# Two slabs of cache rows, each one cache group with keys and values side by side, in place of one slab of keys and one of values

**Profile.** The page is one execution under the profiler, slowest core; times in us unless marked ns, Lnnn a source line. Parts: engine busy times, 40 slices in busy tenths (PEclk is TensorE's granted clock), DMA queues, the critical chain, the costliest instruction groups (busy, mean ns, idle before and its releaser), DMA issues.

```text
span 834.6 us, 6208 instructions; the slowest of 8 cores (827.6 to 834.6 us)
## 1 busy us (share of the span) xinstructions
PE 686.0 (82%) x2772; PEld 247.3 (30%) x2772; DVE 58.6 (7%) x167; ACT 39.9 (5%) x78; POOL 48.8 (6%) x106
## 2 busy tenths in 40 slices
PE   2999999995999999996878977777776777676765
PEld 0233333331344458332322222222222223222221
DVE  0010000010005210000020000000000000000002
ACT  0002000000002100000101100000000000000000
POOL 2038000000003010000000000000000000000000
PEclk9999999998899876997987878787799899989898
DMA  8999999999999999999999999999999999999995
GB/s 251 326 330 347 338 343 338 284 311 302 336 258 320 327 279 344 313 311 317 340 340 346 342 346 343 346 343 345 343 342 342 346 342 344 343 342 343 346 319 151
DMA packets 31222, 270.57 MB, mean 324 GB/s; under 512 B 8084, under 2 KB 10287, under 8 KB 14664
## 3 DMA queue, kind: packets, MB, share of 16 engines
q1 hardware_dynamic: 22972, 256.29, 92.3%
q0 software_dynamic: 3968, 12.30, 4.4%
q10 hardware_dynamic: 4256, 1.59, 1.2%
HBM read 264.23 MB, written 11.98 MB: 331 GB/s over the span
## 4 chain that ended last, share of the span: by engine, by line
DMA 54%; PE 44%; DVE 1%; issue 0%; SPq 0%
PE bank L809 43%; DMA raw<-in_w_f 38%; DMA raw<-in_w_pairs 9%; DMA raw<-in_w_out 4%; DMA raw<-in_w_f_tail 3%; PE bank L812 1%; DVE KT L702 0%; DVE Y L793 0%; DVE SA L686 0%; DVE U L786 0%; DVE STATS L775 0%; SPq L380 0%; DVE KT L701 0%; DVE VAR L782 0%; DVE MV L777 0%
## 5 line engine op out<-in xcount | busy, mean ns | idle before, releaser
L809 PE MATMUL bank<-raw,X1T 128*64 128x512 f32 x704 | 199.0, 718 | 57.3 <-DMA raw<-in_w_f 57.3
L809 PE MATMUL bank<-raw,XA 128*64 128x512 f32 (+3 forms) x480 | 165.6, 570 | 17.2 <-DMA raw<-in_w_pairs 17.2
L809 PE MATMUL bank<-raw,XQ 128*64 128x512 f32 x416 | 134.9, 660 | 11.6 <-DMA raw<-in_w_pairs 11.6
L809 PE MATMUL bank<-raw,HT 128*64 128x512 f32 x352 | 90.5, 658 | 35.1 <-DMA raw<-in_w_f 34.9
L809 PEld LDWEIGHTS bank<-raw,X1T 128*64 128x64 f32 x704 | 54.4, 160 | 192.3 <-issue 103.7
L809 PEld LDWEIGHTS bank<-raw,XA 128*64 128x64 f32 (+1 forms) x480 | 56.3, 159 | 116.3 <-issue 96.4
L809 PEld LDWEIGHTS bank<-raw,HT 128*64 128x64 f32 x352 | 30.4, 150 | 94.2 <-issue 91.6
L809 PEld LDWEIGHTS bank<-raw,XQ 128*64 128x64 f32 x416 | 33.4, 150 | 75.2 <-issue 59.8
L809 PE MATMUL bank<-raw,MIXT 128*64 128x512 f32 x128 | 33.4, 667 | 11.3 <-DMA raw<-in_w_out 11.3
L809 PE MATMUL bank<-raw,OAT 128*64 128x512 f32 x64 | 28.3, 594 | 0.0
L802 DVE TENSOR_TENSOR HP<-bank,SG 128x256 f32<-128x256 f32 x11 | 4.7, 425 | 265.6 <-ACT SG L569 265.6
(11 more groups left out here) (197 smaller groups left out, 241.1 us busy)
## 6 DMA issues: line engine op xcount, KB each, us to landing
raw<-in_w_f SPq DMA_DIRECT2D x64, 2048.0 KB, 32.6
raw<-in_w_pairs SPq DMA_DIRECT2D x20, 2048.0 KB, 25.9
raw<-in_w_gates SPq DMA_DIRECT2D x16, 2048.0 KB, 29.6
raw<-in_w_out SPq DMA_DIRECT2D x8, 2048.0 KB, 33.9
raw<-in_w_merge SPq DMA_DIRECT2D x6, 2048.0 KB, 26.5
raw<-in_w_kvqa SPq DMA_DIRECT2D x4, 1536.0 KB, 34.9
out_new_c<-in_c POOLq DMA_DIRECT2D x12, 384.0 KB, 8.7
raw<-in_c SPq DMA_DIRECT2D x4, 896.0 KB, 25.6
```

What stands on the lines that cost most here:

```text
L809: return nc.tensor.matmul(out, lhsT, rhs, start=start, stop=stop, **kw)
```

**Starting point.**

| what | before |
|---|---|
| time, median of 3 runs | 835.44 us (835.01 to 837.04) |
| the profiled execution: time, span of its slowest core | 836.4 us, 834.6 us |
| spans of the 8 cores | 827.6 to 834.6 us |
| TensorE busy, mean granted clock of that core | 686.0 us (82%), 0.892 |
| moved by DMA | 270.57 MB, mean 324 GB/s |
| DMA packets | 31,222, of them 4,377 from 2 KB to under 8 KB |
| chain that ended last | 54% DMA, 44% TensorE |

**Reference program.**

```python
def dilated_attention_step(q, k, v, cache, win, dil, rel_bias, h0):
    # cache: (DB, Lc, 2, H, Dh), axis 2: 0 = key, 1 = value
    kv_all = jnp.concatenate([cache, jnp.stack([k, v], axis=2)], axis=1)
    idx = lc + jnp.arange(t)[:, None] - jnp.arange(n_keys)[None, :] * dil
    kvg = jnp.take(kv_all, jnp.maximum(idx, 0), axis=1)
    s = jnp.einsum('bthd,btjhd->bhtj', q, kvg[:, :, :, 0]) * SCALE + bias[:, None, :]
    p, lse = softmax_weights(s, None)
    o = jnp.einsum('bhtj,btjhd->bthd', p, kvg[:, :, :, 1])
    return o, jnp.moveaxis(lse, 1, 2), kv_all[:, t:]

# in reference():
h = in_proj(x, w_in[l])                              # q, k, v of all groups, two gates
mix = (sigmoid(ga) * (oa @ w_oa) + sigmoid(gb) * (ob @ w_ob)) @ w_out
h = layer_norm(ALPHA * x + mix, ln1_g, ln1_b)
y = layer_norm(ALPHA * h + (silu(gate) * up) @ w_ffn_out, ln2_g, ln2_b)
```

**Patch.** The slabs now hold one group each: keys and values of a cache row lie side by side in DRAM, and four such rows (16,384 bytes) make one descriptor, for the load and for the store. Group 2's slab comes amid the chunks of the projection `G_KVQA`, group 3's where the keys' slab stood. Keys of group 2 are turned and copied earlier. Once group 2's keys are turned and stored, GpSimd copies group 3's values over them, so that group 3's slot comes free two chunks after its slab. Group 2's slot, with both groups' values, is held until the third chunk of the last gate. The values are multiplied there, within `sample_values`. The copies from DRAM to DRAM are issued at other chunks.

```diff
@@ -72,12 +72,14 @@
 
 
 STREAM = [(g, k) for two in (ORDER[0:2], ORDER[2:4]) for k in range(4) for g in two] \
-    + [(g, k) for g in ORDER[4:8] for k in range(4)] \
-    + [(G_GATE + 2, k) for k in range(2)] + [(G_CK, 0)] + [(G_GATE + 2, k) for k in range(2, 4)] \
-    + [(G_GATE + 3, k) for k in range(3)] + [(G_CV, 0), (G_GATE + 3, 3)]
+    + [(g, k) for g in ORDER[4:7] for k in range(4)] \
+    + [(G_KVQA, 0), (G_KVQA, 1), (G_KEPT, 0), (G_KVQA, 2), (G_KVQA, 3), (G_GATE + 2, 0), (G_GATE + 2, 1),
+       (G_KEPT, 1)] \
+    + [(G_GATE + 2, k) for k in range(2, 4)] + [(G_GATE + 3, k) for k in range(4)]
 USED = {g: STREAM.index((g, 3)) + 1 for g in ORDER}
-C_KEYS, C_VALUES = STREAM.index((G_CK, 0)), STREAM.index((G_CV, 0))
-USED_CK, USED_CV = C_KEYS + 1, C_VALUES + 1
+KEPT = tuple(STREAM.index((G_KEPT, n)) for n in range(2))
+C_VALUES_USED = STREAM.index((G_GATE + 3, 2))
+USED_VALUES = C_VALUES_USED + 1
...
@@ -94,9 +96,11 @@
...
 FREED = list(range(CHUNKS - RING))
-for c in (C_VALUES, C_KEYS):
-    FREED.insert(c + 2, FREED.pop(c))
+FREED.insert(C_VALUES_USED, FREED.pop(KEPT[0]))
+FREED.insert(KEPT[1] + 1, FREED.pop(KEPT[1] - 1))
+FREE_AT = [max(FREED[:n + 1]) + 1 for n in range(len(FREED))]
...
@@ -113,13 +117,13 @@
...
-SHIFT_AT = (16, 18, 20, 22, 24, 26, 28, 30, 35, 37, 42, 44, 46, 48)
+SHIFT_AT = (16, 18, 22, 26, 28, 31, 35, 37, 39, 40, 42, 44, 46, 48)
...
@@ -274,7 +278,7 @@
...
         OHP = place("OHP", [BUCKETS, TZ_1])
-        KT23 = at("KT23", [P, 2, 4, DS, P], stage)
...
@@ -316,21 +321,21 @@
 
         def landed(c):
 
-            return 16 * sum(KEPT_IN.get(n, 1) for n in range(c + 1) if SLOT[n] == SLOT[c])
+            return 16 * sum(3 if n in KEPT else 1 for n in range(c + 1) if SLOT[n] == SLOT[c])
 
         def run_pair(name, runs, step, first, n):
 
             return [bass.AP(t.tensor, t.offset + first, [[step, runs], [1, n]]) for t in (o["new_" + name], a[name])]
 
-        def kept_rows(flat, g, kv, p):
+        def kept_rows(flat, g, p):
 
             n, rows = (DS * NG, DS) if g == 0 else (16 * NG, 16)
             base = 0 if g == 0 else 12 * 1024
-            return flat[base:base + n * 1024].rearrange("(n t v e) -> n t v e", t=rows, v=2, e=W)[p, 0:DS, kv]
+            return flat[base:base + n * 1024].rearrange("(n t v e) -> n t v e", t=rows, v=2, e=W)[p, 0:DS]
 
         def kept(c):
 
-            return raw[SLOT[c]][:, :].rearrange("p (g t e) -> p g t e", g=2, t=DS)
+            return raw[SLOT[c]][:, :].rearrange("p (t v e) -> p t v e", t=DS, v=2)
 
         def halves(job):
             t = TT[:, job, :].rearrange("p (h i m) -> p h i m", h=2, i=4)
@@ -364,14 +369,12 @@
 
                 return w.rearrange("(m k) p e -> m p k e", k=2)[n]
 
-            def load_kept(c, kv):
-
-                for g, name in enumerate(("c2", "c3")):
-                    for first, last in SPREAD:
-                        p = slice(first, last)
-                        sp.dma_start(kept(c)[p, g], kept_rows(a[name], g, kv, p)).then_inc(raw_in[SLOT[c]], 16)
-                    if kv:
-                        sp.dma_start(kept(c)[NG:P, g], a["cv23"][g, 0:1]).then_inc(raw_in[SLOT[c]], 16)
+            def load_kept(c, g, name):
+
+                for first, last in SPREAD:
+                    p = slice(first, last)
+                    sp.dma_start(kept(c)[p], kept_rows(a[name], g, p)).then_inc(raw_in[SLOT[c]], 16)
+                sp.dma_start(kept(c)[NG:P, :, 1], a["cv23"][g, 0:1]).then_inc(raw_in[SLOT[c]], 16)
 
             xa = a["xa"].rearrange("(m k) (q s) t e -> m (k q) (s t) e", k=2, s=2)
             for c in range(CHUNKS):
@@ -380,11 +383,12 @@
                     sp.dma_start(XA[:, 4 * m:4 * m + 4, 0:SEQ + DS], xa[m]).then_inc(xa_in[m], 16)
                 if c >= RING:
                     last = FREED[c - RING]
-                    sp.wait_ge(chunk_used, last + 1)
-                    if last in (C_KEYS, C_VALUES):
-                        sp.wait_ge(kept_out[int(last == C_VALUES)], 64)
-                if c in (C_KEYS, C_VALUES):
-                    load_kept(c, int(c == C_VALUES))
+                    sp.wait_ge(chunk_used, FREE_AT[c - RING])
+                    if last in KEPT:
+                        sp.wait_ge(kept_out[KEPT.index(last)], 32)
+                        sp.wait_ge(values_moved, 1)
+                if c in KEPT:
+                    load_kept(c, KEPT.index(c), ("c2", "c3")[KEPT.index(c)])
                     continue
                 dst = raw[SLOT[c]][:, :]
                 pair = dst.rearrange("p (k e) -> p k e", k=2)
@@ -444,13 +448,13 @@
                         pool.wait_ge(chunk_used, c)
                         pool.dma_start(*run_pair(*PIECES[n])).then_inc(copy_out, 16)
 
-            def store_kept(c, kv):
-
+            def store_kept(g, name):
+
+                c = KEPT[g]
                 pool.wait_ge(raw_in[SLOT[c]], landed(c))
-                for g, name in enumerate(("c2", "c3")):
-                    for first, last in SPREAD:
-                        p = slice(first, last)
-                        pool.dma_start(kept_rows(o["new_" + name], g, kv, p), kept(c)[p, g]).then_inc(kept_out[kv], 16)
+                for first, last in SPREAD:
+                    p = slice(first, last)
+                    pool.dma_start(kept_rows(o["new_" + name], g, p), kept(c)[p]).then_inc(kept_out[g], 16)
 
             for j in range(4):
                 q = slice(32 * j, 32 * j + 32)
@@ -474,26 +478,30 @@
                 for par in range(2):
                     q = slice(64 * par, 64 * par + 64)
                     nc.gpsimd.tensor_copy(QBD[q, g, :, DS * par:DS * par + DS], QBT[g][q, :, OWN:T]).then_inc(qbd_done, 1)
-            shift(shifted, USED[G_KVQA])
-            store_kept(C_KEYS, 0)
-            pool.wait_ge(turn_copied, 7)
+            shift(shifted, KEPT[0])
+            store_kept(0, "c2")
+            shift(KEPT[0], USED[G_KVQA])
+            pool.wait_ge(turn_copied, 11)
             for t in range(2):
                 for kv in range(KVH):
                     q = slice(64 * kv, 64 * kv + 64)
                     nc.gpsimd.tensor_copy(by4(QAS[q, kv, 16 * t:16 * t + 16]), QAT[t][q, :, OWN:T]).then_inc(qbd_done, 1)
 
+            store_kept(1, "c3")
+            pool.wait_ge(chunk_used, KEPT[0] + 1)
+            pool.wait_ge(kept_out[0], 32)
+            pool.wait_ge(qbd_done, 10)
+            nc.gpsimd.tensor_copy(kept(KEPT[0])[:, :, 0], kept(KEPT[1])[:, :, 1]).then_inc(values_moved, 1)
             pool.wait_ge(own_copied, COPIED[G_KVQA])
             for n, (g, rows) in enumerate(((G_Q2K1, 64), (G_V1Q1, 0), (G_V2K2, 64), (G_V2K2, 0), (G_V3K3, 64), (G_V3K3, 0))):
                 pool.dma_start(o["kvb"][n], NAT[rows:rows + T, g, :]).then_inc(kv_out, 16)
             pool.dma_start(o["kva"], NAT[0:T, G_KVQA, 0:WA]).then_inc(kv_out, 16)
 
-            shift(USED[G_KVQA], USED_CV)
-            store_kept(C_VALUES, 1)
-            pool.wait_ge(chunk_used, USED_CV)
+            shift(USED[G_KVQA], USED_VALUES)
+            pool.wait_ge(chunk_used, USED_VALUES)
             pool.wait_ge(kv_out, 16 * 7)
             pool.dma_start(LNR[:, :, :, :], a["lnr"]).then_inc(late_in, 16)
-            shift(USED_CV, C_F1)
-
+            shift(USED_VALUES, C_F1)
 
         @block.scalar
...
@@ -622,11 +630,18 @@
                 nc.vector.tensor_copy(dst, src).then_inc(extra_copied, 1)
 
             def turn_copy(job, n=W):
-                dve.wait_ge(turned, job + 1)
+                dve.wait_ge(turned, job + 1 + 4 * (job > 5))
                 if job in (5, 6):
                     src = by4(bank[7][:, :])[:, :, M:M + OWN] if job == 5 else by4(bank[6][:, 0:4 * M])[:, :, 0:OWN]
                     nc.vector.tensor_copy(by4(QAP[:, job - 5, :]), src)
                 nc.vector.tensor_copy(TT[:, job, 0:n], bank[6 + job % 2][:, 0:n]).then_inc(turn_copied, 1)
+
+            def keys_copies(g, job):
+
+                nc.vector.tensor_copy(KEYS_T[g][:, :, :, NG], KN0[:, g])
+                for t in range(DS):
+                    dve.wait_ge(turned, job + t + 1)
+                    nc.vector.tensor_copy(KEYS_T[g][:, :, t, 0:NG], by4(bank[6 + t % 2][:, :])[:, :, 0:NG]).then_inc(turn_copied, 1)
 
             for n in range(2):
                 extra(V1N[:, n, :], bank[2 + n][:, :], G_V1Q1)
@@ -650,6 +665,8 @@
             extra(X2N[:, :], bank[2][:, :], G_V2K2)
             turn_copy(4)
             turn_copy(5)
+            dve.wait_ge(first_keys_in, 32)
+            keys_copies(0, 6)
 
 
             dve.wait_ge(bias_done, 6)
@@ -692,14 +709,7 @@
             dve.wait_ge(nm_done, 2)
             nc.vector.tensor_tensor(ESA[:, :], SINK[:, :], NMA[:, :], ALU.add).then_inc(nm_done, 1)
 
-            for n in range(2 * DS):
-                g, t = divmod(n, DS)
-                dve.wait_ge(turned, 9 + n)
-                if n == 0:
-                    dve.wait_ge(first_keys_in, 32)
-                if t == 0:
```

(59 more changed lines are left out.)

**Predicted.** The prediction took transfers to bound the kernel nearly everywhere, with TensorE close behind around the slabs. From 835.4 us it took 8 us of saved transfer time and added 2 us for a dry queue: 829.4, predicted as 829.5 us, range 824 to 836.

**After the run.** The edit cost 1.8% of the run time.

The changed kernel is slower: 851.86 us, median of 6 runs (846.29 to 865.93), against 835.75 us (6 runs) for the kernel before. One run of each, 865.93 and 872.87 us, fell in a slower state and is left out of the ratio. The ratio is 1.0179, with a 95% interval of 1.0156 to 1.0203, so 13 to 17 us were lost where a gain was forecast. The profiled execution took 847.2 us, its slowest core 845.0 us.

A forecast was written before the change was run, and what follows sets the result against it.

The forecast's parts named there:

- the busy DMA engines bound the kernel, and that the end follows the transfers from 370 us on: Nearly the whole kernel: transfers bound it, DMA share about 1.0; TensorE idles half the time again by 370 us.
- descriptors of 16,384 bytes would take back 8 of the 12.3 us lost around the slabs: Keys' and values' slabs: 6.8 and 5.5 us lost against 345 GB/s, 3 to 4 from DRAM-to-DRAM copies; larger descriptors save 8.
- data that come earlier are harmless, as TensorE has a backlog from 230 us on: From 230 us: TensorE is the slower side, so earlier data only enlarge its backlog; values were used at least 9 us later.
- four to five slots are enough, at a cost of 2 us: Ring while groups 2 and 3 hold slots: four left, one in TensorE's hands, barely enough; 2 us for a dry queue.
- the ring would hold a larger lead until TensorE has caught up: Up to 370 us: the gain arrives if the ring holds a lead of 17 us, some three chunks at 6 us each.
- The case told for the slower side: Held slots and GpSimd's copy and store stall SP's queue some 12 us during TensorE's backlog: 839 us; slower had chance 0.13.

**Why the prediction was wrong.**

The main cause of the measured 16 us (851.86 against 835.75 us) is that the slabs, the two blocks of 2 MB with cache rows, are divided into transfers of 112, 15 and 1 partitions and so load at well under the rate of weights: 229 GB/s where the kernel before moved 345. The change put both of them ahead of the last two chunks of the third gate, where TensorE had no backlog to live on. With each slab loaded by one transfer of 128 partitions, and nothing else changed, the ratio to the kernel before fell from 1.0179 to 1.0048, which is 11 of the 15 us that the first ratio stands for. In the mean of the 8 cores the DMA engines' packet time rose by 6.1 us with the change and fell by 10.4 us with one transfer of 128 partitions for each slab (called whole transfers below). The rest, and a little more, came back when the group 2 slot was freed early as well (0.9970). That the new order is what lets slow loads reach the end is argued from the waits told below; no run moved the slabs back and left the rest.

- **That the busy DMA engines bound the kernel, and that the end follows the transfers from 370 us on.** Right. The lag of transfers, 14.6 us at 360 us, is still 16.3 us at 600 us (9.4 and 10.9 us in the mean of the 8 cores).
- **That descriptors of 16,384 bytes would take back 8 of the 12.3 us lost around the slabs.** This is the step that failed. The low rates around the slabs were put down to the size of the pieces. But per byte next to nothing changed: a piece of 2,048 bytes took 166 and 144 ns in the mean over the two slabs before, which is 1,328 and 1,152 ns for 16,384 bytes, and a descriptor of 16,384 bytes took 1,214 and 1,348 ns in the mean within the two slabs of the changed kernel. What the two have in common is the division over partitions. Only with 128 partitions at once did size pay: 135 and 152 ns for 2,048 bytes (1,080 and 1,216 for 16,384) against 765 and 863 ns in one piece. In the forecast's sum this term stood as 8 us less. Measured over the whole kernel, the DMA engines' packet time rose by 6.1 us in the mean of the 8 cores (823.8 for 817.7 us). In the changed kernel fewer packets (28,562 for 31,222) saved no time.
- **That data that come earlier are harmless, as TensorE has a backlog from 230 us on.** Wrong for the new order. Before, only one slab of 2 MB had to land ahead of the last two chunks of the third gate; now both have to. TensorE waited 9.9 us for slab and gate weights between 250 and 290 us, where it had waited for none, and finished the third gate 12.5 us later. Waits alone do not say this: with one transfer for each slab it still waited 6.2 us there, half of it for the copies of turned keys, but finished the third gate only 2.2 us later than before (at 290.9 us, for 301.2 and 288.7). From there to 380 us it is the slower side, so the delay stayed: 13.9 us at the end of the fourth gate.
- **That four to five slots are enough, at a cost of 2 us.** Too small. The DMA share was 0.22 between 340 and 350 us (0.48 in the mean of the 8 cores, 0.89 before). Freeing group 2's slot early was worth 4 us with divided loads and 6.5 us with whole transfers. With divided loads part of the gap stayed (0.71 in the mean of the cores), so TensorE's lateness empties the queue as well as the slot.
- **That the ring would hold a larger lead until TensorE has caught up.** It depended on the slots. With whole transfers and the slot held, the mean of the 8 cores went from 2.5 us ahead at 320 us to 1.8 us behind at 360 us. With whole transfers and the slot freed it went from 2.9 to 4.6 us ahead, and the slowest core from 3.6 to 0.7 us. The kernel before with its slabs in transfers of 128 partitions measured 1.0001; its loads saved only some 1.5 us, so it does not tell how much of a real gain would be kept.
- **The case told for the slower side**, a stall of SP's queue by held slots and by GpSimd's copy, at 839 us, named the held slots rightly and missed the larger part.

What stays open: the products with cached values now stand inside the third chunk of the last gate, so that this chunk is handed back late. No run moved them. How much of the dry stretch that accounts for isn't known, nor what the lower granted clock beside them cost (0.50 between 330 and 340 us, 0.64 before). The copies from DRAM to DRAM at other chunks were not tested alone either. Between 284 and 324 us a core ran 54 of their packets in the changed kernel and 31 before (means of the 8 cores), and a weight packet took 910 ns in place of 827. In the kernel with the slot freed, GpSimd's copy was gone too; it takes 1.9 us on an engine that then waits, but its own share wasn't measured.

**What to carry to other kernels.**

A low rate at a DMA share of 1.0 says that packets take long, not why. Before blaming descriptor size, compare the time of one packet per byte with that of a stream that runs well, and look at which partitions are written together: here loads of 112 with 15 or 16 partitions, or of 64 and 64, amid a stream of 128-partition loads held the whole queue to 222 to 244 GB/s. Look at all cores, too: the slowest core of one execution had a far drier or fuller queue here than the mean of the eight (0.98 for 0.89 in the kernel before, 0.22 for 0.48 in the changed one). Where an in-order consumer is the slower side, a ring's slots limited how much saved transfer time was kept (freeing one was worth 6.5 us with fast loads), so count what is queued at the longest pause of that consumer. Moving a load forward in a shared stream moves everything behind it back by its bytes; check for each wait that follows whether the consumer has that much work in hand.

**What the runs showed of the hardware.**

- The shortest packets of 16,384 bytes from DRAM to SBUF took 608 to 611 ns in all kernels (26.8 GB/s for one DMA engine at 611). In transfers to 128 partitions the median is 613 ns for group 2's slab, 759 ns while group 3's came in beside gate weights, and 627 to 678 ns for weights (500 to 700 us). In transfers to 112 with 15 or 16, or to 64 partitions, it lies at 1,174 to 1,313 ns, close to twice the shortest.
- By the Trainium skill, SBUF — State Buffer, section on the DMA port swizzle, SBUF has 16 DMA ports with about 27 GB/s each, partitions 0 to 63 reach only eight of them, and a port serves four partitions and the four that lie 32 above. The 26.8 GB/s of the shortest packets and the doubling with 64 partitions agree with this. By the same table partitions 112 to 126 lie on four ports. Which engine writes which partition of a transfer of 112 no trace here shows; two engines at one port for most of the time would give such a doubling.
- Stores out of the same slabs, divided in the same way, show nothing of the kind: 729 ns for 16,384 bytes in the mean in the changed kernel, and 159 ns (median) for packets of 4,096 bytes before. The slow direction is the write into SBUF.
- Packets of 24,576 bytes of the copies from DRAM to DRAM took 1,263 ns in the mean before (19.5 GB/s for one engine, for 21.5 of weights at 762 ns) and 1,370 ns in the changed kernel. Weight packets of 16,384 bytes took 884 ns in the mean between 350 and 370 us, with such copies and weight packets of 8,192 bytes beside them and no slab, and 764 ns between 500 and 600 us with neither (kernel before, means of the 8 cores). What the copies alone cost was not separated.
